# A three-pass f32 layer: operand sums of the down projection formed in DRAM by accumulating DMAs

### What does this kernel compute?

```python
z = rmsnorm(h, g_mix) @ w_in                    # (1056, 1024) @ (1024, 3072)
u_ssm, u_pool, gate_ssm, gate_pool = split(z)
a_out = ssm_branch(u_ssm, ...)                  # state-space branch, then a GLU
p_out = pool_branch(u_pool, ...)                # trailing means over 2, 4, 8, 16 frames, four groups
h = h + (sigmoid(gate_ssm) * a_out + sigmoid(gate_pool) * p_out) @ w_out
n2 = rmsnorm(h, g_ffn)
f = silu(n2 @ w_ffn_gate) * (n2 @ w_ffn_up)     # (1056, 2816)
h = h + f @ w_ffn_down                          # (2816, 1024)
y = rmsnorm(h, g_final)
```

### Which lines change?

The four weight sums of every group and duo are laid down in a DRAM scratch `s_dram` during the pool groups: SyncE copies one block (`base_sum`), POOL adds the other with an accumulating DMA, DRAM to DRAM (`add_sum`, 40 of them of 256 KB). The four activation sums of groups 1 to 4 are made in the same way during the pairs (`base_block`, `add_block`, 16 of 528 KB), the last of them while the first duos run. An accumulating DMA only adds, so some quarters of f are multiplied by -1 as they are made (`turned`), and signs are put right later (`scale=-1.0` in the splits, SUB in `add_out`). The duos and groups then load their sums ready-made (`load_sums`, `load_t`); POOL's four sums for each duo go, as do VectorE's four for each of groups 1 to 4, and the order of the activation splits between the additions is changed. Group 0's activation sums stay on VectorE.

```diff
+T_ORDER = (T1, T3, T2, T4)
+S_ORDER = (0, 2, 1, 3)
+S_SPOTS = {22: (10, 11), 23: (12, 13), 24: (14, 15), 25: (16, 17), 26: (18,), 27: (19,)}
...
+        def turned(c, q):
+            return c + 1 < N_GU and quarter(q)[1] == c % 2
...
+            def base_sum(t):                                            # SyncE
+                n, g = t // GROUPS, t % GROUPS
+                if t > 1:
+                    sp.wait_ge(s_base[t % 2], 16 * (t // 2))
+                sp.dma_start(s_dram[g, S_ORDER[n]].rearrange("a r n -> r a n"),
+                             w_blocks(g, *S_FIRST[S_ORDER[n]]).rearrange("a r n -> r a n")).then_inc(s_base[t % 2], 16)
...
                 pool_slab(g, 0)
+                base_sum(4 * g + 4)
...
+            def load_sums(d):
+                g, st = d // 2, duo_st(d)
+                for r in range(2):
+                    sp.wait_ge(s_acc[r], 64 * GROUPS)
+                for i, n in ((4, 2), (1, 0), (2, 1), (5, 3)):
+                    sp.dma_start(duo_raw(d, i).rearrange("p (k n) -> p k n", k=2),
+                                 s_dram[g, n, d % 2].rearrange("(k p) n -> p k n", p=P)).then_inc(sum_in[st], 16)
+            def base_block(g, j):
+                h, t = {T1: (0, 1), T3: (0, 1), T2: (1, 1), T4: (1, 0)}[j]
+                sp.dma_start(t_dram[g, T_ORDER.index(j)], f_rows(g, h, t)).then_inc(t_base, 16)
+            def load_t(g):
+                sp.wait_ge(t_acc, 64 * g)
+                for j in (T1, T2, T3, T4):
+                    sp.dma_start(down_raw(g, j), t_dram[g, T_ORDER.index(j)].rearrange("(k p) t -> p k t", p=P)
+                                 ).then_inc(t_in_place, 16)
...
                     load_duo(1)
+                    load_sums(0)
                     load_acc(3)
                 spill_f(c)
+                if c + 1 == N_GU:
+                    sp.wait_ge(f_out, 64 * N_GU)
+                    load_sums(1)
...
                     load_duo(d)
+                    load_sums(d)
                     if d % 2 == 0:
                         if g + 2 < GROUPS:
                             load_f(g + 2)
                         else:
                             load_last_f()
+                    elif g + 2 < GROUPS:
+                        load_t(g + 2)
...
+            def add_sum(t, a):                                          # POOL
+                n, g = t // GROUPS, t % GROUPS
+                k = S_ORDER[n]
+                src = {0: w_blocks(g, 1, 1), 1: s_dram[g, 0], 2: w_blocks(g, 0, 0), 3: s_dram[g, 1]}[k]
+                pool.wait_ge(s_base[t % 2], 16 * (t // 2 + 1))
+                if t > 1:
+                    pool.wait_ge(s_acc[t % 2], 32 * (t // 2))
+                pool.dma_start(s_dram[g, k, a], src[a], accum_op=ALU.add,
+                               max_dma_last_dim=8192 if k % 2 else 8 * P).then_inc(s_acc[t % 2], 16)
...
             for s in range(8, S_GLU):
+                if S_POOL <= s < S_POOL + 10:
+                    add_sum(s - S_POOL, 0)
                 lo(s, s % 2, 2 * P if s >= S_POOL and s % 4 == 3 else SLAB)
+                if S_POOL <= s < S_POOL + 10:
+                    add_sum(s - S_POOL, 1)
+                for t in S_SPOTS.get(s, ()):
+                    add_sum(t, 0)
+                    add_sum(t, 1)
...
                 for i in (1, 2, 3):
                     low(p, i)
+                add_block(p)
...
+            def add_block(p):
+                if p < 9 or p >= 9 + 4 * (GROUPS - 1):
+                    return
+                g, i = (p - 9) // 4 + 1, (p - 9) % 4
+                src = (f_rows(g, 0, 0), f_rows(g, 1, 1), t_dram[g, 0], t_dram[g, 2])[i]
...
+                pool.dma_start(t_dram[g, i], src, accum_op=ALU.add, max_dma_last_dim=8192 if i > 1 else 4 * HALF).then_inc(t_acc, 16)
...
             def duo_low(d):
-                pool.tensor_tensor(s1, a21, a22, ALU.add).then_inc(sums_ready, 1)
-                pool.wait_ge(sums_ready, s0 + 1)
-                pool.tensor_tensor(s2, s1, a11, ALU.subtract).then_inc(sums_ready, 1)
-                pool.tensor_tensor(a21, a11, a21, ALU.subtract).then_inc(sums_ready, 1)
-                pool.wait_ge(sums_ready, s0 + 2)
-                pool.tensor_tensor(s3, a12, s2, ALU.subtract).then_inc(sums_ready, 1)
-                pool.wait_ge(sums_ready, s0 + 4)
                 for i in range(7):
                     pool.wait_ge(piece_hi, f + i + 1)
...
+                if turned(c, q):
+                    dve.scalar_tensor_tensor(at_quarter(gs, q), at_quarter(gs, q), -1.0, x, MUL, MUL).then_inc(f_ready, 1)
...
-                        first = ((None, None, None, (down_sum, T1)), ((down_sum, T2), (down_sum, T3), (down_sum, T4), None),
-                                 ((down_lo, B11), (down_lo, B21), (down_lo, B22), None))
...
+                        first = ((None, None, None, None), (None, None, (down_lo, B11), (down_lo, B21)),
+                                 ((down_lo, B22), None, (down_lo, T1), (down_lo, T2)), ((down_lo, T3), None, (down_lo, T4), None))
+                        other = ((None, (down_lo, B11), None, (down_lo, B21)), (None, (down_lo, B22), None, (down_lo, T1)),
+                                 (None, (down_lo, T2), None, (down_lo, T3)), (None, (down_lo, T4), None, None))
```

More of the change, by code:

```diff
@@ L70 @@
 DOWN_LOWS = (B11, B21, B22, T1, T2, T3, T4)
+T_ORDER = (T1, T3, T2, T4)
+S_ORDER = (0, 2, 1, 3)
+S_SPOTS = {22: (10, 11), 23: (12, 13), 24: (14, 15), 25: (16, 17), 26: (18,), 27: (19,)}
+S_FIRST = {0: (1, 0), 1: (0, 0), 2: (1, 0), 3: (0, 1)}
+NEGATED = (T2, B21)
 FIRST_HIGHS = (B11, B21, T1, T2, T3, T4, B22)
@@ L348, in f_block, with f_rows, w_blocks @@
             return f_raw[:, 2 * h:2 * h + 2, t * HALF:(t + 1) * HALF]
+        def f_rows(g, h, t):
+            return f_dram[(4 * g + 2 * h) * P:(4 * g + 2 * h + 2) * P, t * HALF:(t + 1) * HALF]
+        def w_blocks(g, m, h):
+            rows = w_d_rows[(4 * g + 2 * h) * P:(4 * g + 2 * h + 2) * P, :]
+            return rows.rearrange("r (a m n) -> m a r n", a=2, m=2)[m]
         def duo_st(d):
@@ L431, in hybrid_layer @@
         down_t, down_hi_ready, down_lo_ready = sem("down_t"), sem("down_hi_ready"), sem("down_lo_ready")
+        t_base, t_acc, t_in_place = sem("t_base"), sem("t_acc"), sem("t_in_place")
         last_in, t_hi_ready, t_lo_ready = sem("last_in"), sem("t_hi_ready"), sem("t_lo_ready")
@@ L436, in hybrid_layer @@
         small_out = sem("small_out")
+        s_base, s_acc = [sem("s_base0"), sem("s_base1")], [sem("s_acc0"), sem("s_acc1")]
+        sum_in = [sem("sum_in0"), sem("sum_in1")]
         xt_in = [sem(f"xt_in{k}") for k in range(KD)]
@@ L446, in hybrid_layer @@
         w_d = t_in["w_ffn_down"][0].rearrange("(k p) n -> p k n", p=P)
+        w_d_rows = t_in["w_ffn_down"][0]
         pool_w = t_in["pool_w"][0]
@@ L454, in hybrid_layer @@
         f_dram = nc.dram_tensor("f_scratch", [2 * N_GU * P, T], F32).ap()
+        t_dram = nc.dram_tensor("t_scratch", [GROUPS, 4, 2 * P, HALF], F32).ap()
+        s_dram = nc.dram_tensor("s_scratch", [GROUPS, 4, 2, 2 * P, 2 * P], F32).ap()
         x_p, x_s = t_in["x_prompt"][0], t_in["x_sample"][0]
@@ L530, in _ @@
             gate_slab(4)
+            base_sum(0)
             sp.wait_ge(ut_out, 16)
@@ L536, in _ @@
             gate_slab(5)
+            base_sum(1)
             spill_gate(2)
@@ L545, in _ @@
             gate_slab(6)
+            base_sum(2)
             spill_gate(3)
             gate_slab(7)
+            base_sum(3)
             sp.wait_ge(v_turn, ROUNDS)
@@ L571, in _ @@
                 pool_slab(g, 1)
+                base_sum(4 * g + 5)
                 if g == 0:
@@ L574, in _ @@
                 pool_slab(g, 2)
+                base_sum(4 * g + 6)
                 if g == 0:
@@ L577, in _ @@
                 pool_w_slab(g)
+                base_sum(4 * g + 7)
                 if g:
@@ L637, in load_f @@
                 if g:
-                    sp.wait_ge(down_t, 4 * g)
+                    sp.wait_ge(down_t, 4)
                     sp.wait_ge(down_lo_ready, 7 * (g - 1) + (3 if g > 1 else 5))
@@ L645, in load_f @@
                         sp.wait_ge(down_lo_ready, 7)
-                    sp.dma_start(f_raw[:, 2 * h:2 * h + 2, :], f_dram[(4 * g + 2 * h) * P:(4 * g + 2 * h + 2) * P, :].rearrange(
+                    n = T if h or g == 0 else HALF
+                    sp.dma_start(f_raw[:, 2 * h:2 * h + 2, 0:n], f_dram[(4 * g + 2 * h) * P:(4 * g + 2 * h + 2) * P, 0:n].rearrange(
                         "(k p) t -> p k t", p=P)).then_inc(f_in[h], 16)
@@ L652, in load_duo @@
                 for m in range(2):
-                    sp.dma_start(pairs_at[st][:, m, :].rearrange("p (k n) -> p k n", k=4),
-                                 w_d[:, 4 * g:4 * g + 4, half * 4 * P + 2 * m * P:half * 4 * P + 2 * (m + 1) * P]
-                                 ).then_inc(pair_in[st], 16)
+                    c0 = half * 4 * P + 2 * m * P
```

(106 more changed lines are left out.)

### What did one profiled run look like?

One profiled execution on the slowest core, in us unless ns is written; L12 is line 12 of the kernel. 1 busy time (PEld: TensorE's weight loads), 2 busy tenths in 40 slices (PEclk: granted clock), 3 DMA queues, 4 the chain that ended last, 5 costly groups with the idle time before them and its releaser, 6 DMA issues.

```text
span 1254.3 us, 21565 instructions
## 1 busy us (share of the span) xinstructions
PE 1222.4 (97%) x8924; PEld 1211.9 (97%) x8924; DVE 882.0 (70%) x1058; ACT 454.4 (36%) x658; POOL 629.8 (50%) x380
## 2 busy tenths in 40 slices
PE   7999999999999999999999999999999899999997
PEld 7999999999999999999999999999999899999996
DVE  6795698828646545685765587775765899889645
ACT  5613311425222234543333343433343342334322
POOL 2322112121222122456666676666666988988824
PEclk9999999999999999989999999999999999999997
DMA  9269522155154454313223322132312732242203
GB/s 329 89 148 168 112 96 65 60 122 165 47 176 138 133 163 155 113 35 98 73 77 130 102 69 85 52 102 70 101 40 99 251 127 69 103 137 69 68 2 139
DMA packets 142987, 137.24 MB, mean 109 GB/s; under 512 B 10640, under 2 KB 123408, under 8 KB 142896
## 3 DMA queue, kind: packets, MB, share of 16 engines
q1 hardware_dynamic: 141744, 135.90, 35.7%
q10 hardware_dynamic: 1152, 0.06, 0.1%
HBM read 99.02 MB, written 33.65 MB: 106 GB/s over the span
## 4 chain that ended last, share of the span: by engine, by line
PE 82%; DVE 11%; issue 4%; ACT 1%; DMA 1%; POOL 1%; SPq 0%; DVEq 0%; POOLq 0%; ACTq 0%
PE psum L939 34%; PE psum L748 29%; PE psum L997 11%; PE psum L1014 2%; DVE acc L1582 2%; DVE S L1582 2%; DVE low_of L1582 1%; DVE raw_at L1582 1%; PE psum L768 1%; DVE sc_a L1582 1%; DVE sc_b L1582 1%; DMA xs<-in_x_turned 1%; PE psum L1030 1%; PE psum L860 1%; POOL w_lo L1481 1%
## 5 line engine op out<-in xcount | busy, mean ns | idle before, releaser
L1481 POOL TENSOR_TENSOR w_lo<-stage,w_hi 128x1024 fp32r<-128x1024 f32 (+1 forms) x44 | 106.5, 2422 | 385.3 <-ACT w_hi L1072 374.1
L939 PE MATMUL psum<-low_of,w_hi 128*128 128x264 f32 x1176 | 239.1, 285 | 0.0
L939 PEld LDWEIGHTS psum<-low_of,w_hi 128*128 128x128 f32 x1176 | 182.7, 188 | 0.0
L748 PE MATMUL psum<-x_hi,w_hi 128*128 128x352 f32 x720 | 155.0, 324 | 1.1 <-DVE UP L1582 0.5
L748 PE MATMUL psum<-x_hi,w_lo 128*128 128x352 f32 x720 | 154.2, 323 | 0.0
L748 PE MATMUL psum<-x_lo,w_hi 128*128 128x352 f32 x720 | 154.2, 323 | 0.0
L1582 DVE TENSOR_TENSOR acc<-psum,acc 128x528 f32<-128x528 f32 (+2 forms) x164 | 107.4, 674 | 46.1 <-PE psum L997 36.4
L939 PE MATMUL psum<-hi_a,w_hi 128*128 128x264 f32 x672 | 137.0, 285 | 0.0
L939 PE MATMUL psum<-hi_a,w_lo 128*128 128x264 f32 x672 | 135.8, 283 | 0.0
L748 PEld LDWEIGHTS psum<-x_hi,w_hi 128*128 128x128 f32 x720 | 121.5, 188 | 2.0 <-issue 1.0
L1501 POOL TENSOR_TENSOR w_lo<-pair_y,w_hi 128x512 fp32r<-128x512 f32 x55 | 86.8, 1577 | 72.6 <-ACT w_hi L1290 66.2
(11 more groups left out here) (342 smaller groups left out, 2638.2 us busy)
## 6 DMA issues: line engine op xcount, KB each, us to landing
f_scratch<-gs SPq DMA_DIRECT2D x44, 264.0 KB, 2.1
f_raw<-f_scratch SPq DMA_DIRECT2D x11, 1056.0 KB, 5.2
stage<-in_w_in SPq DMA_DIRECT2D x22, 512.0 KB, 4.8
pair_y<-in_w_ffn_gate SPq DMA_DIRECT2D x22, 512.0 KB, 5.1
stage<-in_w_ffn_up SPq DMA_DIRECT2D x22, 512.0 KB, 4.7
pair_y<-in_w_ffn_down SPq DMA_DIRECT2D x10, 512.0 KB, 4.2
stage<-in_w_ffn_down SPq DMA_DIRECT2D x10, 512.0 KB, 4.1
xs<-in_x_turned SPq DMA_DIRECT2D x8, 528.0 KB, 7.8
```

Of the source, the lines that this page charges most:

```text
L748: mm = pe.matmul(banks[:, b, 0:BLK], w[:, slot, col:col + P], x[:, k, b * BLK:(b + 1) * BLK], start=(i == 0 and step == 0), stop=(i == len ...
L939: mm = pe.matmul(out[:, b, :], w[:, slot, k * P:(k + 1) * P], x[:, b * HB:(b + 1) * HB], start=(first and k == 0 and step == 0), stop=(k = ...
L1481: pool.tensor_tensor(to[:, slot, 0:cols], stage[:, slot, 0:cols], hi[:, slot, 0:cols], ALU.subtract).then_inc(lo_ready, 1)
```

### How fast was the old version?

| | before |
|---|---|
| median of 3 runs | 1256.36 us (1254.93 to 1256.56) |
| the profiled execution's own time | 1256.12 us |
| its span | 1254.3 us |
| PE / DVE / ACT / POOL busy, share of the span | 97% / 70% / 36% / 50% |
| DMA queue of SyncE, share of 16 DMA engines | 35.7%, 135.90 MB |
| HBM read, written | 99.02 MB, 33.65 MB |
| the weights' issues for the down projection | 20 of 512 KB, 4.1 and 4.2 us to landing |

### Did it help?

The kernel now needs 3.6% more time.

The changed kernel takes 1300.22 us (median; 1298.32 to 1303.24) against 1255.64 us for the kernel before beside it: a ratio of 1.0361, 95% interval 1.0335 to 1.0388. It is slower by some 45 us. The profiled execution took 1298.32 us, its span is 1296.5 us.

The account below looks back on a forecast made before the run. TensorE was taken to bound the kernel nearly everywhere; of its 8.8 us idle in the down projection, most of 4.7 us of late additions and perhaps a third of the rest gave 5 us: 1251.5 us, 1245.5 to 1264 in 8 of 10.

Parts of the forecast that it names:

- What is added lies beside the path: Pairs: one accumulating DMA issue each fits some 6 us of POOL room; DMA runs at 0.28 to 0.48 of capacity.
- That clears most of the 4.7 us of late additions: Down projection: some 37 us of sums off VectorE and 40 sums off POOL clear most of TensorE's 4.7 us wait.
- the forecast gain of 5 us: Down projection: most of 4.7 us of late additions and perhaps a third of the rest, under a ceiling of 8.8 us.
- The strongest way to the other side: Pool groups or pairs: accumulating DMAs hold POOL's queue, 17 us lost against 5 gained, 1268 us; slower by over 0.2%: 0.22.

### Why was the prediction wrong?

The prediction was 1251.5 us, a gain of 5; measured were 1300.22, a loss of some 45. The main cause of the 45 us is where the new work stands: in the engines' in-order queues, behind waits for other engines, and on the DMA engines while another transfer is awaited. Three places make 37 us of it. With ScalarE's split of T4, one of f's four block sums, moved back from the fourth to the third tile of each group the kernel took 1284.69 us (15.5 less), with two copies of f blocks issued ahead of the residual's loads 1289.31 (10.9 less), with ten of the twenty weight sums added after the state-space branch's output y had gone through DRAM 1288.89 (11.3 less), and with all three 1262.97. With VectorE's splits also back in the places that they had before the change it is 1258.3 us, level with the kernel before (ratio 0.9998 to 1.0033), with every sum that the change moved still made by accumulating DMAs.

- **"What is added lies beside the path"** is the step that failed. It set the room in the engines (6 us of POOL's time in each pair, DMA engines busy for 0.28 to 0.48) against the work added. In that sense it was right: TensorE stayed busy for 412 of 412 us in the pairs, and POOL's accumulating DMAs took 0.8 to 0.9 us each to issue. But a queue in order passes a wait on to everything behind it. In the last pair POOL's accumulating DMA waited 14.8 us for copies that SyncE issued only behind loads waiting for that pair's own third product (6 us until the first was issued, 8.2 until the second had landed); TensorE lost 9.9 us and, with the granted clock at a mean of 0.73 in the stretch of that idle time (partly at the lower of its two levels, 1.2 of 2.4 GHz) against 0.97 with the copies issued first, some 3 us more (from the pairs' start to the down projection 442.0 us instead of 429.1).

- **The order of the splits was passed over.** A split of an activation rounds its high part on ScalarE and subtracts it on VectorE for the low part. The change moves T4's split on ScalarE by one tile, and the prediction did not speak of it. It closes a circle: the split stands behind six weight splits, the last of which needs a late product of the tile; VectorE waits for the split with three finished additions behind it; TensorE's next product needs one of them. The price is up to 4.4 us of TensorE, three times, and 15.5 us of the kernel's time with the clock that goes with it.

- **The share of the DMA engines was read as an average**, and only behind 553 us. From 270 to 318 us it was 0.91 in the changed kernel (0.53 before), and there y goes to DRAM and back, with the GLU stage waiting for it. This way took 28.3 us instead of 16.8. With the accumulating DMAs moved out of it it took 20.0, with the weight sums back on POOL 16.7 us. The stores also start 4 to 5.5 us late, and the rest of the loss ahead of the GLU, 8.1 us with the three edits, goes when the weight sums' DMAs go (the GLU's first tile at 344.65 us, before 344.11).

- **"That clears most of the 4.7 us of late additions"**, the forecast gain of 5 us, was argued from load alone and held only once the order was put back. VectorE lost some 35 us of work in the down projection, and with the three edits nothing came of it: 647.8 us from the pairs to the last part, before 648.3. The change had pulled VectorE's splits forward to right behind ScalarE's, so that it waited 12.0 us for ScalarE, where it had never waited before. With the splits in their old places these waits were gone, and the last four of the five groups took 163.7 us without any idle time of TensorE, before the change 170.1 with 4.0 us of it: 6.3 us gained, somewhat over the 5 forecast for the whole. The first group took 3.9 us more, so that 2.5 us are left over the whole stretch. No run separates what of the 6.3 us is VectorE's relief and what is POOL's.

- **The strongest way to the other side**, POOL held by accumulating DMAs at about 0.3 us of TensorE for each of 56, named the right queue and the wrong form: one long wait of 9.9 us instead of many short ones, and that one from the order of SyncE's queue. DMAs that hold POOL are there too: in the pool groups POOL stood 58.5 us in front of issues of accumulating DMAs. Beside the late start of y's stores, TensorE's waits there for POOL's low parts are 1.6 us in all (1.2 before).

What stays open: how much of the late start of y's stores is POOL held by its issues and how much SyncE's own copies; no run separates them. The trace of the changed kernel points to POOL: y is ready at 268.27 us, the slab's load that stands ahead of its stores in SyncE's queue is issued at 269.47, right behind a low part that POOL ended at 269.44 after it had stood 5.13 us in front of an accumulating DMA; the copy behind that load takes 0.54 us to issue. Open too is why the additions were later than before the change (11.7 us of waits against 4.7) when the weight sums were back on POOL and VectorE's splits in their new places.

### What carries over to other kernels?

Before moving work to an idle queue, write down for each new instruction what it waits for and what stands behind it in its queue, and follow that across engines until it comes back to the product that waits; a circle through three in-order queues cost 15.5 us here, three times the gain that was forecast. Room must be read in the stretch where a round trip through DRAM is awaited, not over the span. Taking load off an engine gained nothing here while its position in the order made it wait for another; with the same load in the old, later places it gained 6.3 us over four groups. So place an engine's work by what waits for it, not as early as its input allows.

### What did the runs show of the hardware?

An accumulating DMA, DRAM to DRAM, of 256 KB with pieces of 1 KB landed 5.5 us after its issue (median of 20), one of 528 KB with long pieces in 5.3 us. POOL did not issue the next DMA in 1 KB pieces while the one before was under way: it stood in front of it 16 times, up to 7.7 us and 58.5 us in all, with no wait of the program that the profile shows, and each time it went on 0.26 to 0.34 us after the one before had landed (at 265.88 us one lands, at 266.15 the next is issued). Of those of 256 KB in long pieces it issued up to four back to back, 3.17 us for the four. Why is not shown. The groups of POOL's DMA issues in the changed kernel (count, busy, mean ns of one, idle before):

```profile
L1574 POOL DMA_DIRECT2D s_scratch<-in_w_ffn_down x20 | 18.0, 899 | 58.5 <-issue 58.5
L1574 POOL DMA_DIRECT2D s_scratch<-s_scratch x20 | 15.8, 1026 | 5.4 <-DMA s_scratch<-s_scratch 4.9 <-issue 0.5
L1641 POOL DMA_DIRECT2D t_scratch<-f_scratch x8 | 7.1, 883 | 14.8 <-issue 14.8
```

The one late addition that was left with the old places has an unexpected form. VectorE's and POOL's rows there:

```profile
1026.55 6.48 DVE L1689 TENSOR_TENSOR low_of<-f_raw,low_of 128x1056 fp32r<-128x1056 f32 x1
...
1026.07 0.82 POOL L1644 DMA_DIRECT2D t_scratch<-t_scratch  x1
1026.63 1.57 POOL L1652 TENSOR_TENSOR stage_low<-stage,w_lo 128x512 fp32r<-128x512 f32 x1
1027.89 1.56 POOL L1652 TENSOR_TENSOR odd_low<-sums_odd,w_hi 128x512 fp32r<-128x512 f32 x1
1029.14 1.54 POOL L1652 TENSOR_TENSOR stage_low<-stage,w_lo 128x512 fp32r<-128x512 f32 x1
1030.39 1.50 POOL L1652 TENSOR_TENSOR pair_y_low<-pair_y,w_hi 128x512 fp32r<-128x512 f32 x1
```

A VectorE operation that takes 1.24 us alone took 6.48, until four operations of POOL, back to back behind its DMA issue, were through; TensorE waited 4.0 us. In the kernel before, where POOL issues no DMA, no such VectorE operation took over 2.4 us in the down projection. VectorE operations of 4.4 to 4.7 us stand beside such a POOL issue in three other runs. The Trainium skill, SBUF — State Buffer, section "SBUF: two separate sides", says that VectorE and GpSimd share one pair of SBUF ports under a lock held for a whole instruction, the other engine being blocked, when the VectorE instruction has two inputs in SBUF and the GpSimd one reads SBUF, as these do. The trace agrees as far as 6.48 against 1.24 us goes. That VectorE's operation waited out four of POOL's is read from these rows; the lock itself is in no trace, and no run shows why it went so.
